# Stores of the heads awaited in the last stage, its weights copied to bf16 in DRAM, two state buffers, longer handovers in the plan

**Trace summary.** The page is one execution under the profiler, slowest core; times in us unless marked ns, Lnnn a source line. Parts: engine busy times, 40 slices in busy tenths (PEclk is TensorE's granted clock), DMA queues, the critical chain, the costliest instruction groups (busy, mean ns, idle before and its releaser), DMA issues. The chain is left out here.

```text
span 1388.9 us, 29001 instructions; the slowest of 8 cores (1376.9 to 1388.9 us)
## 1 busy us (share of the span) xinstructions
PE 1146.3 (83%) x9032; PEld 627.1 (45%) x9032; DVE 777.7 (56%) x1376; ACT 795.9 (57%) x1600; POOL 485.7 (35%) x766
## 2 busy tenths in 40 slices
PE   1457888888878978979988898899970899999996
PEld 1333354544444544545555545555550354444442
DVE  0273667847848668676685767968540112333334
ACT  1641767868868778777667566757640113333332
POOL 2323243433333434617355546645350110111110
PEclk9968999999989979989999899989775898999999
DMA  9944222022003103122404131222299811131114
GB/s 163 287 94 76 46 38 45 13 39 45 5 16 50 28 19 50 32 73 41 99 9 106 21 85 33 71 50 49 70 145 177 201 38 46 60 122 62 61 57 151
DMA packets 58915, 99.80 MB, mean 72 GB/s; under 512 B 12792, under 2 KB 38936, under 8 KB 55184
## 3 DMA queue, kind: packets, MB, share of 16 engines
q0 software_dynamic: 9456, 33.97, 16.5%
q1 hardware_dynamic: 49312, 63.98, 15.3%
HBM read 105.24 MB, written 27.11 MB: 95 GB/s over the span
## 5 line engine op out<-in xcount | busy, mean ns | idle before, releaser
L1294 PE MATMUL ps_B<-sb_hT,sb_wt 128*128 128x512 bf16 x1024 | 274.6, 399 | 16.1 <-PEq L525 6.1
L1356 PE MATMUL ps_B<-sb_hT,sb_arena 128*128 128x512 bf16 x1024 | 271.5, 391 | 14.8 <-ACT sb_arena L1530 5.8
L63 ACT ACT_TABLE_LOAD x162 | 207.8, 1283 | 79.9 <-PE ps_B L1857 33.6
L1650 DVE SCALAR_TENSOR_TENSOR sb_arena<-sb_arena,sb_vecs 128x1024 f32<-128x1024 f32 x144 | 204.8, 1423 | 29.9 <-POOL sb_arena L1109 26.5
L1857 PE MATMUL ps_B<-sb_hT,sb_arena 128*128 128x512 bf16 (+1 forms) x640 | 127.6, 343 | 36.3 <-PEq L1011 31.6
L1600 ACT ACTIVATE sb_arena<-ps_B 128x256 bf16<-128x256 f32 x224 | 87.5, 396 | 108.1 <-PE ps_B L1403 107.0
L1294 PEld LDWEIGHTS ps_B<-sb_hT,sb_wt 128*128 128x128 bf16 x1024 | 92.6, 101 | 111.7 <-issue 38.9
L1912 DVE TENSOR_TENSOR sb_arena<-ps_B,sb_arena 128x512 f32<-128x512 f32 (+1 forms) x66 | 44.8, 678 | 164.2 <-PE ps_B L1857 125.7
L1356 PEld LDWEIGHTS ps_B<-sb_hT,sb_arena 128*128 128x128 bf16 x1024 | 89.5, 99 | 97.3 <-issue 28.3
L1889 ACT ACTIVATE sb_arena<-ps_B 128x512 bf16<-128x512 f32 (+1 forms) x66 | 38.8, 588 | 129.7 <-PE ps_B L1857 129.6
L1708 DVE CAST_PREDICATED sb_arena<-sb_mkb,ps_B 128x256 bf16<-128x256 uint16 x160 | 69.0, 432 | 65.4 <-PE ps_B L1413 64.5
(11 more groups left out here) (278 smaller groups left out, 2270.0 us busy)
## 6 DMA issues: line engine op xcount, KB each, us to landing
sb_arena<-xp SPq DMA_DIRECT2D x8, 1024.0 KB, 21.7
sb_wt<-w_head POOLq DMA_DIRECT2D x8, 1024.0 KB, 11.4
sb_arena<-w_bra POOLq DMA_DIRECT2D x32, 256.0 KB, 5.6
S_s<-sb_arena SPq DMA_DIRECT2D x8, 1024.0 KB, 5.7
sb_arena<-xp SPq DMA_DIRECT2D x16, 512.0 KB, 4.2
y_p<-sb_arena SPq DMA_DIRECT2D x16, 512.0 KB, 2.9
sb_wt<-ada_w POOLq DMA_DIRECT2D x4, 1024.0 KB, 13.8
za_scratch<-sb_arena SPq DMA_DIRECT2D x32, 128.0 KB, 2.9
```

What stands on the lines that cost most here:

```text
L63: self.act.preload_act_table_set(self.SETS[name])
L1294: ins = pe.matmul(out=B[0][:, :], lhsT=wt[:, k, j * 128:(j + 1) * 128], rhs=hT[:, k, t0:t0 + 512], start=(k == 0), stop=(k == 7))
L1356: ins = pe.matmul(out=B[1][:, :], lhsT=wA[:, j, k, :], rhs=hT[:, k, t0:t0 + 512], start=(k == 0), stop=(k == 7))
L1650: d_c[j].up(dve.scalar_tensor_tensor(out=acc, in0=pres[j][:, t:t + HW], scalar=vecs[:, V_CB + t * 24 + ch:V_CB + t * 24 + ch + 1], in1=acc ...
```

**Timings so far.**

| what | value |
|---|---|
| median of 3 runs | 1390.72 us (1389.24 to 1393.03) |
| profiled execution | 1390.53 us |
| span of its slowest core | 1388.9 us |
| spans of the 8 cores | 1376.9 to 1388.9 us |
| TensorE busy | 1146.3 us (83%) |
| VectorE, ScalarE, GpSimd busy | 777.7, 795.9, 485.7 us |
| window 990 to 1040 us | TensorE busy 40.25 of 50, granted clock 0.84, DMA 0.71, 118 GB/s |
| window 1040 to 1080 us | TensorE busy 3.87 of 40, granted clock 0.50, DMA 1.03, 192 GB/s |
| window 1080 to 1120 us | TensorE busy 38.03 of 40, granted clock 0.93, DMA 0.70, 144 GB/s |
| window 1160 to 1389 us | TensorE busy 218.44 of 229, granted clock 0.99, DMA 0.24, 81 GB/s |

**Computes.**

```python
proj = h @ w_in                                    # h: normalised input, per sequence
hA, cA, bA, zA, qkv, zB, beta_raw, alpha_raw, gA, gB = split(proj)
yA = ((bA * causal_conv3(cA * hA)) * silu(zA)) @ w_out_a
q, k, v = split(silu(causal_conv4(qkv)))           # 8 heads, 128 x 128 state each
# per head and chunk: v_new = u - w @ S; o = qd @ S + attn @ v_new; S = S * decay + kd.T @ v_new
o, S = gated_delta_chunked(l2norm(q), l2norm(k), v, sigmoid(beta_raw), g, s0)
yB = (rmsnorm(o, onorm_w) * silu(zB)) @ w_out_b
merged = sigmoid(gA) * yA + sigmoid(gB) * yB
y = x + gate * rmsnorm(merged @ w_o, norm_post)
# outputs: y, the last rows of both convolutions, the states S, for prompts and samples
```

**Modification.** Four things change. The end of the head stage no longer waits for the stores of `S_p`, `xbs`, `za`, `S_s` and the tails; the last stage waits for them, each where it is needed or at its end. GpSimd copies the weights of the last stage from f32 to bf16 within DRAM, in 14 parts, one after each of the first 14 half blocks of branch A, and the loads to SBUF read the copies. The scan's state has two buffers, used by even and odd heads. In the scheduler the handover is 0.45 us for 0.35, and a head's first state update no longer waits for the store of the head before, but for that of two heads before.

```diff
-            yield st("dve", ("scan", u, "S"), 0.35, ("scan", u, "upd"), *([("scan", u - 1, "Sout")] if u and u % (NG * GC) == 0 else []))
+            yield st("dve", ("scan", u, "S"), 0.35, ("scan", u, "upd"), *([("scan", u - NG * GC - 1, "Sout")] if u > NG * GC and u % (NG * GC) == 0 else []))
...
-    plan = Plan(0.35)
+    plan = Plan(0.45)
...
+    gate_h = nc.dram_tensor("w_gate_half", [8, 128, 8 * 256], BF16).ap()
+    out_a_h, out_b_h, o_h = [nc.dram_tensor(f"{n}_half", [2, 128, 8 * 512], BF16).ap() for n in ("w_out_a", "w_out_b", "w_o")]
...
-        S = ar.f32(128); Sbs = [ar.bf16(128), ar.bf16(128)]; yb = ar.bf16(128)
+        Sr = [ar.f32(128), ar.f32(128)]; Sbs = [ar.bf16(128), ar.bf16(128)]; yb = ar.bf16(128)
...
-                        sp.dma_start(out=S_p_d[h], in_=S).then_inc(s_S, 16)
-                sp.wait_ge(s_S, 16 * NH)
-                for i in range(2):
-                    sp.wait_ge(s_xo[i], 16 * NH * 2)
-                    sp.wait_ge(s_za[i], 16 * 16)
-                sp.wait_ge(s_tq, 32)
-                sp.wait_ge(s_so, 16 * NH)
+                        sp.dma_start(out=S_p_d[h], in_=Sr[h % 2]).then_inc(s_S[h % 2], 16)
...
                 def load_gates(i):
-                    g_.dma_start(out=t_gw[:, i * 4:i * 4 + 4, :], in_=w_gate[i * 4:i * 4 + 4].rearrange("f p x -> p f x")).then_inc(s_gw[i], 16)
+                    g_.wait_ge(s_half, 16 * len(halves))
+                    g_.dma_start(out=t_gw[:, i * 4:i * 4 + 4, :], in_=gate_h[i * 4:i * 4 + 4].rearrange("f p x -> p f x")).then_inc(s_gw[i], 16)
...
+                halves = [(gate_h[f], w_gate[f]) for f in range(8)]
+                for i in range(2):
+                    halves += [(out_a_h[i], w_out_a[i]), (out_b_h[i], w_out_b[i]), (o_h[i], w_o[i])]
...
                             if b and f < 7:
                                 load_a(f + 1, 0, 1)
+                            if v < len(halves):
+                                g_.dma_start(out=halves[v][0], in_=halves[v][1]).then_inc(s_half, 16)
...
-                                if h:
-                                    dve.wait_ge(s_S, 16 * h)
+                                if h >= 2:
+                                    dve.wait_ge(s_S[h % 2], 16 * (h // 2))
...
# last stage, SyncE, after the loads of block 0 of the head stage and before block_in(1)
+                for i in range(2):
+                    sp.wait_ge(s_xo[i], 16 * NH * 2)
+                    sp.wait_ge(s_za[i], 16 * 16)
+                sp.wait_ge(s_so, 16 * NH)
                 block_in(1)
...
# last stage, SyncE, at its end
+                sp.wait_ge(s_tq, 32)
+                for i in range(2):
+                    sp.wait_ge(s_S[i], 16 * NH // 2)
...
# last stage, VectorE, at its start
+                for i in range(2):
+                    dve.wait_ge(s_xo[i], 16 * NH * 2)
```

More of the change, by code:

```diff
@@ L462, in build_nc @@
         qkv_s = sb("qkv_s", [128, 3, 8, NS]); qs_s, ks_s, vs_s = [qkv_s[:, j] for j in range(3)]
-        arena_t = sb("arena", [128, 31500])
+        arena_t = sb("arena", [128, 31550])
         B = [psb(f"B{i}", [128, 512]) for i in range(8)]
@@ L474, in col @@
             return t[:, c * 8 + h:c * 8 + h + 1]
-        ar = Arena(arena_t, 31500)
+        ar = Arena(arena_t, 31550)
         xt = [ar.f32(2 * D) for _ in range(8)]
@@ L897, in build_nc @@
         s_xo = [sem(f"xo_out{i}") for i in range(2)]
-        s_S = sem("S_out")
+        s_S = [sem(f"S_out{i}") for i in range(2)]
         JS = (1, 0, 2, 3)
@@ L925, in build_nc @@
         s_gw = [sem(f"gw_in{i}") for i in range(2)]; s_woa = [sem(f"woa_in{i}") for i in range(2)]; s_wob = [sem(f"wob_in{i}") for i in range(2)]
-        s_b0 = sem("block0_in")
+        s_b0 = sem("block0_in"); s_half = sem("weights_half")
         t_gw = arena_t[:, 0:8192].bitcast(BF16).rearrange("p (f x) -> p f x", f=8)
@@ L1077, in load_out_b @@
                         g_.wait_ge(g_p[s].sem, g_p[s].at(G // 2, "qg"))
-                    g_.dma_start(out=t_ring[1 + i], in_=wt3(w_out_b[i])).then_inc(s_wob[i], 16)
+                    g_.dma_start(out=t_ring[1 + i], in_=wt3(out_b_h[i])).then_inc(s_wob[i], 16)
                 load_a(0, 0, 1, 3, 2)
                 load(1)
+                halves = [(gate_h[f], w_gate[f]) for f in range(8)]
+                for i in range(2):
+                    halves += [(out_a_h[i], w_out_a[i]), (out_b_h[i], w_out_b[i]), (o_h[i], w_o[i])]
                 for s in range(2):
@@ L1136, in _ @@
                                 for i2 in range(2):
-                                    g_.dma_start(out=wts[i2][:], in_=wt3(w_out_a[i2])).then_inc(s_woa[i2], 16)
+                                    g_.dma_start(out=wts[i2][:], in_=wt3(out_a_h[i2])).then_inc(s_woa[i2], 16)
                     elif kind == "S":
@@ L1714, in _ @@
                         h, c = i // (NG * GC), i % (NG * GC)
+                        S = Sr[h % 2]
                         if name == "S":
@@ L1821, in _ @@
                 for i in range(2):
-                    g_.dma_start(out=wo_b[i], in_=wt3(w_o[i])).then_inc(s_wo2[i], 16)
+                    g_.dma_start(out=wo_b[i], in_=wt3(o_h[i])).then_inc(s_wo2[i], 16)
                 for u, (nb, fo) in enumerate(UNITS):
```

**Estimate beforehand.** The prediction took a hole between two stages, not an engine's work, to set the end where the change acts. Sum: 1390.7 - 25 + 2 - 1 = 1366.7; it predicted 1366 us, 8 in 10 between 1353 and 1380.

**Outcome.** Faster: a run takes 2.6% less time than it did.

The changed kernel takes 1353.47 us (median of 4 runs, 1351.71 to 1359.49) for 1390.24 us before (4 runs): a ratio of 0.9739, with a 95% interval of 0.9720 to 0.9758. That is 36.8 us less. The forecast was 1366 us and a range of 1353 to 1380 us.

What follows compares the result with a forecast made beforehand.

Steps and rivals of the forecast that it cites:

- The hole, read as traffic: Between head and last stage: f32 weight loads hold SyncE's store queue; bf16 shrinks TensorE's idle 31.6 to about 7 us.
- The landing of the last state store: At the head stage's end: the last stores' landing no longer holds that end; part of the 25 us saved.
- The moved waits: Waits for stores leave the head stage's end; counted with lighter weight traffic in the 25 us saved at the hole.
- The longer handovers reorder every engine: In the head stage: the new order was taken as zero, with a spread of 8 us either way.
- 1 us saved: In the scan: the second state buffer removes waits of only 3.5 us, partly off the path, so 1 us saved.
- 2 us for weights that come late: Copies of 10 MB, 68 us of DMA in 14 pieces while DMA is mostly idle: 2 us charged for late weights.

**Why the prediction was right in its direction and short in its size.**

**The measured 36.8 us have two causes, and the larger is the longer handover.** It reordered the head stage: alone, with nothing else changed, it took the kernel from 1387.8 to 1361.5 us, with 21.9 us less before the last product of that stage (mean of the cores). The second is the bf16 copies, which shortened the hole between the stages, TensorE's idle time from the last product of the head stage to the first of the last stage. Alone they cut it from 27.1 to 8.4 us, but took the kernel only from 1389.1 to 1380.4 us, as they cost 8.1 us in the head stage. With the longer handover in place, copies, moved waits and state buffers together bring another 8 us (1361.5 to 1353.5). In the whole change the head stage ends 16.4 us earlier and the hole is 18.7 us shorter.

**The hole, read as traffic: right.** The prediction said that f32 weight loads held SyncE's queue for 23.84 us and so delayed the last stores, and that the hole would shrink from 31.6 to about 7 us. On the slowest core it went from 31.62 to 8.37 us, 23.25 of the 25 us forecast. With the f32 loads put back and all else kept, one store held the queue for 21.85 us again. The landing of the last state store, which the prediction also named, took SyncE 7.3 to 11.6 us of waiting on the eight cores before, and 1.1 to 3.2 us with the copies alone. The prediction had the hole end 2 to 3 us after GpSimd's last tile, or a few us later; it ended 5.3 us after it (1041.34 to 1046.68 us). On the mean of the cores the hole lost 18.7 us, as the slowest core had the longest one.

**The moved waits: named as a cause, and worth little once the copies are there.** The prediction had moved waits and lighter traffic in one term of 25 us and did not split it. With all waits for stores put back the hole was 9.9 us for 8.4, and with the copies alone, waits in place, it was 8.4. Moved waits without copies gave a hole of 16.8 us but 12.2 us more in the last stage, where TensorE stood 8.6 us before the first block's load.

**"The longer handovers reorder every engine; I take it as zero, with a spread of 8 us": the step that failed.** It measured 21.9 us alone, and the changed kernel at 0.35 us takes 1396.6 us, 43 us more than at 0.45. The term missed by almost three times its own spread, and it is why the time came out at the lowest end of the range.

**The state buffers, "1 us saved": wrong in sign at the old handover.** The prediction counted only the 3.5 us of waits for state stores. But freeing the first update in the plan also gave another order on every engine. The two together, with nothing else changed, made the kernel slower, 1398.0 us for 1389.1, with 14.6 us more in the head stage; that the order did it is likely and not shown apart. At 0.45 us no such loss shows: without the copies the changed kernel's head stage ends 2.0 us after that of the old kernel with the same handover, within the 2.6 us by which two executions differ.

**The copies, "2 us for weights that come late": a larger cost, by another way.** Alone they cost 8.1 us in the head stage, and TensorE's idle time there hardly moved (130.9 us for 130.5). What rose was its busy time, 805.5 us for 797.8, at a granted clock of 0.913 for 0.920. At 0.45 us the cost reads as 3.5 us (last product at 1033.3 with, at 1029.8 without copies), or 0.9 us by the run with copies and the waits put back (1030.7), so it is not clear of the scatter.

**The sum, and the luck in it.** The prediction's terms for the head stage were +2, -1 and 0, together +1 us; measured were -16.4 us on the mean of the cores, of which the handover alone would be -21.9. For the hole it had -25 us; measured were -18.7. The misses of 17.4 and 6.3 us pull opposite ways, and only because of that does the time lie inside the range, 0.5 us above its lower end.

Two levels of TensorE's clock show in the products behind the hole. The first group of eight starts at 1046.68 and the next at 1050.04 us, 0.42 us per product of 512 columns; the groups at 1052.67 and 1054.40 us are 0.216 us per product apart. The Trainium skill, page "TensorE: Matmul & The Clock Gate", section "Wait — 56ns, not 53.3ns?", gives 426.7 ns from start to start at 1.2 GHz and 215.7 ns at 2.4 GHz; the trace agrees. The cost of restarting behind the hole is 2.5 us here: the first two groups take 3.36 and 2.63 us, and 1.73 us each at the higher level. Over the eight cores it is 1.3 to 2.9 us behind the long hole and 1.3 to 2.5 us behind the short one, and the rest of the kernel took 305.9 us before and after.

The Trainium skill, page "DMA: Bandwidth & Descriptors", section "SWDGE vs HWDGE vs iDMA", says that a DMA whose source and destination types differ is issued from GpSimd only. This kernel issues them so: the added copies all stand on q0, 44.45 MB for 33.97, with 63.98 MB on q1 in both. No run tries another engine.

What stays open: why one order leaves TensorE 17 us less idle, since its waits are spread over hundreds of short ones; and what lowers the granted clock in the slower orders. That the clock falls with the copies was measured once, in eight cores of one execution, from values rounded to 0.01, and no run tells their traffic from the small shifts of timing that they cause. The old kernel was run at 0.35 and 0.45 us only, so no run shows how the other handovers would do without the rest of the change.

**What to carry to other kernels.**

A constant in the planner of a static schedule is a change of the whole kernel: four handovers in the same kernel gave 1396.6, 1367.9, 1353.5 and 1375.2 us at 0.35, 0.40, 0.45 and 0.50. Forecast such a term with a spread of 20 us or more, not of 8, and judge a small edit of the plan only after the handover has been tuned again for it. Where a hole stands between stages, look first at what holds the queue of the engine that issues the last stores: waits that were moved away here came back in part as a wait for the next loads, 8.6 us, as long as the traffic was the same.

**What the runs showed of the hardware that was not expected.**

- A dma_start of a 128 KB store can hold SyncE's queue for 23.84 us while f32 weights are loaded on another engine's queue; the like store took 2.81 us, and the last one 0.32 us, when the weights came as bf16.
- The remaining hole of 8.4 us is the same on all eight cores (8.37 us each) and with the copies alone. From the last store's issue at 1041.42 us to the first product at 1046.68 us pass 5.3 us in which the profile shows no work of an engine; since the kernel with copies alone still awaits its stores and has the same hole, their landing must have fitted into it (3.8 us for the last one on core 1).
- TensorE's busy time over the same products differed by 27 us (790.7 to 818.0, the lowest in the changed kernel without copies), and the granted clock, 0.929 to 0.895, accounts for it: busy time times clock stays within 731 to 737 us.
